# All adaLN modulation in the first stage, and three w_up slices loaded during the output projection

## What was changed

The first stage computes all 12 blocks of modulation. The own-token stage computes none: its buffers, loads and matmuls are gone, and its loads of x no longer stand behind loads of w_ada on SyncE's queue. The addition of 1 to the FFN's scale moves from behind the scan to the first stage. In the output projection GpSimd's queue gets the loads of w_up slices 0, 1 and 2, each when the H tiles in its place have been read (after the head norm of tiles 5, 10 and 15); after the projection only slices 3 and 4 are left.

```diff
--- before.py
+++ after.py
@@ -265,7 +265,7 @@
     wa = [ARENA32[:, A_HT // 2 + i * 4096:A_HT // 2 + (i + 1) * 4096].rearrange("p (k n) -> p k n", k=8) for i in range(2)]
     t_wa = [T("wa0"), T("wa1")]
     modrow = sb("modrow", [2, 512]); t_modrow = T("modrow")
-    for blk in range(4):
+    for blk in range(12):
         bi = blk % 2
         p.op("sp", lambda e, blk=blk, bi=bi: e.dma_start(
             out=wa[bi], in_=w_ada_d[:, blk * 512:(blk + 1) * 512].rearrange("(k p) n -> p k n", p=128)),
@@ -283,6 +283,7 @@
             in1=b_adaT[:, blk * 4:(blk + 1) * 4].unsqueeze(2).to_broadcast([128, 4, 2]), op=ALU.add),
             reads=[PT[2 + pbk], t_bada], writes=[t_mod])
     p.op("dve", lambda e: e.tensor_scalar_add(out=mod[:, 8:16, :], in0=mod[:, 8:16, :], scalar1=1.0), reads=[t_mod], writes=[t_mod])
+    p.op("dve", lambda e: e.tensor_scalar_add(out=mod[:, 32:40, :], in0=mod[:, 32:40, :], scalar1=1.0), reads=[t_mod], writes=[t_mod])
     fence0 = sb("fence0", [128, 1])
     p.op("dve", lambda e: e.memset(fence0[:], 0.0), writes=t_wa + t_hT_all)
     xt = [sb("xt%d" % i, [128, D]) for i in range(2)]
@@ -621,33 +622,8 @@
         p.op("sp", lambda e: e.dma_start(out=hT[:, :, 1 + i * 128:1 + (i + 1) * 128], in_=qk_d[i].rearrange("p (a b) -> p a b", a=8)),
              reads=[t_qkd[i]], writes=[t_hTt[i]], dma=t_hTt[i])
 
-    wa3 = [PA[:, 3088 + i * 1024:3088 + (i + 1) * 1024].rearrange("p (k n) -> p k n", k=8) for i in range(2)]; t_wa3 = [T("wa3_0"), T("wa3_1")]
-
-    def mod3_dma(qb):
-        sl_ = qb % 2
-        c0 = 2048 + qb * 128
-        p.op("sp", lambda e: e.dma_start(out=wa3[sl_], in_=w_ada_d[:, c0:c0 + 128].rearrange("(k p) n -> p k n", p=128)), writes=[t_wa3[sl_]], dma=t_wa3[sl_])
-
-    def mod3_tile(i):
-        for h2 in range(2):
-            qb = 2 * i + h2
-            for k in range(8):
-                p.op("pe", lambda e, k=k, h2=h2: e.matmul(PB[4][0:2, h2 * 128:(h2 + 1) * 128], lhsT=siluc[:, k, :], rhs=wa3[h2][:, k, :],
-                                                          start=(k == 0), stop=(k == 7)), reads=[t_wa3[h2], t_siluc], writes=[PT[4]])
-        p.op("act", lambda e: e.activation(out=modrow[:, 0:256], in_=PB[4][0:2, 0:256], func=AF.Copy), reads=[PT[4]], writes=[t_modrow])
-        for h2 in range(2):
-            p.op("pe", lambda e, h2=h2: e.transpose(PB[4][:, 256 + h2 * 2:256 + h2 * 2 + 2], modrow[0:2, h2 * 128:(h2 + 1) * 128], ident[0:2, 0:2]),
-                 reads=[t_modrow, t_cst], writes=[PT[4]])
-        p.op("dve", lambda e: e.tensor_tensor(out=mod[:, 16 + 2 * i:16 + 2 * i + 2, :], in0=PB[4][:, 256:260].rearrange("p (j v) -> p j v", v=2),
-                                              in1=b_adaT[:, 16 + 2 * i:16 + 2 * i + 2].unsqueeze(2).to_broadcast([128, 2, 2]), op=ALU.add),
-             reads=[PT[4], t_bada], writes=[t_mod])
-        if i + 1 < NT:
-            mod3_dma(2 * (i + 1)); mod3_dma(2 * (i + 1) + 1)
-
-    mod3_dma(0); mod3_dma(1)
     drain(gen_G(0))
     for i in range(NT):
-        mod3_tile(i)
         if i + 2 < NT:
             own_T(i + 2)
         drain(gen_Q(i), gen_G(i + 1) if i + 1 < NT else None)
@@ -758,7 +734,6 @@
 
     for j in range(NT):
         scan_pair(j)
-    p.op("dve", lambda e: e.tensor_scalar_add(out=mod[:, 32:40, :], in0=mod[:, 32:40, :], scalar1=1.0), reads=[t_mod], writes=[t_mod])
 
     A_WDN = 8 * 2 * DFF
     A_SP = A_WDN + NFC * D
@@ -828,8 +803,8 @@
 
     def loads_yaog(i):
         s2 = i % 2
-        p.op("sp", lambda e: e.dma_start(out=ya_in[s2][:], in_=ya_d[i]), reads=[t_yad[i]], writes=[t_ya_in[s2]] + t_wa3, dma=t_ya_in[s2])
-        p.op("sp", lambda e: e.dma_start(out=og_in[s2][:], in_=og_d[i]), reads=[t_ogd[i]], writes=[t_og_in[s2]] + t_wa3, dma=t_og_in[s2])
+        p.op("sp", lambda e: e.dma_start(out=ya_in[s2][:], in_=ya_d[i]), reads=[t_yad[i]], writes=[t_ya_in[s2]], dma=t_ya_in[s2])
+        p.op("sp", lambda e: e.dma_start(out=og_in[s2][:], in_=og_d[i]), reads=[t_ogd[i]], writes=[t_og_in[s2]], dma=t_og_in[s2])
 
     def loads_x(i):
         s2 = i % 2
@@ -881,9 +856,18 @@
     if NT > 2:
         loads_yaog(2)
     out_mm(0)
+    def wup_into_dead_H(k, h_tiles):
+        p.op("pool", lambda e: e.dma_start(out=w_up[:, k, :], in_=w_up_d[k * 128:(k + 1) * 128, :]), writes=[t_wup] + h_tiles, dma=t_wup)
+
     for i in range(NT):
         if i + 1 < NT:
             headnorm(i + 1)
+            if i + 1 == 5:
+                wup_into_dead_H(0, t_H[0:6])
+            elif i + 1 == 10:
+                wup_into_dead_H(1, t_H[5:11])
+            elif i + 1 == 15:
+                wup_into_dead_H(2, t_H[10:16])
             if i + 3 < NT:
                 loads_yaog(i + 3)
             out_mm(i + 1)
@@ -901,7 +885,7 @@
     t_fenceB = T("fenceB")
     newB = [t_ln2g, t_ln2b, t_g2bc, t_gT, t_fenceB]
     p.op("dve", lambda e: e.memset(fence[:], 0.0), writes=everything + newB)
-    for k in range(5):
+    for k in (3, 4):
         p.op("pool", lambda e, k=k: e.dma_start(out=w_up[:, k, :], in_=w_up_d[k * 128:(k + 1) * 128, :]), reads=[t_fenceB], writes=[t_wup], dma=t_wup)
     for k in range(14, NFC):
         p.op("pool", lambda e, k=k: e.dma_start(out=w_dn[:, k, :], in_=w_dn_d[k * 128:(k + 1) * 128, :]), reads=[t_fenceB], writes=[t_wdn], dma=t_wdn)
```

## What the kernel has to compute

```python
mod_x = jnp.einsum('bd,de->be', jax.nn.silu(c), w_ada[l]) + b_ada[l]      # w_ada: 1024 x 6144
mod_c = jnp.einsum('d,de->e', jax.nn.silu(c_ctx), w_ada[l]) + b_ada[l]
sh1, sc1, g1, sh2, sc2, g2 = jnp.split(mod_x[:, None, :], 6, axis=-1)
csh1, csc1, cg1, csh2, csc2, cg2 = jnp.split(mod_c, 6, axis=-1)
hc = ctx * (1 + csc1) + csh1                    # context: only the mLSTM's final state is used
_, _, ctx_state = mlstm_branch(einsum(hc, w_in[2 * GMLP_W:]), *mparams, zero_state(B))
hx = x * (1 + sc1) + sh1
px = jnp.einsum('bld,dn->bln', hx, w_in[l])
ya = gmlp_mix(px[..., :GMLP_W], px[..., GMLP_W:2 * GMLP_W], gmlp_ln_g[l], gmlp_ws[l], gmlp_bs[l])
hb, o_pre, _ = mlstm_branch(px[..., 2 * GMLP_W:], *mparams, ctx_state)
x = layer_norm(ALPHA * x + g1 * mixer_out(ya, hb, o_pre, mix_norm_g[l], w_out[l]), ln1_g[l], ln1_b[l])
f_x = conv_ffn(x * (1 + sc2) + sh2, w_up[l], ffn_conv_w[l], ffn_conv_b[l], w_down[l], rows)
x = layer_norm(ALPHA * x + g2 * f_x, ln2_g[l], ln2_b[l])
```

## Where the time went without the edit

| | |
|---|---|
| median of 3 executions | 3083.02 us (3077.14 to 3091.97) |
| profiled execution: its own time, its span | 3103.3 us, 3101.7 us (slowest core; the fastest 3061.4 us) |
| busy share PE, DVE, ACT, POOL | 53%, 40%, 34%, 10% |
| chain that ended last: DVE, PE, issue, DMA, ACT | 27%, 27%, 15%, 13%, 13% |
| mean GB/s in the first of 40 slices (77.5 us each) | 196 |
| w_ada, 4 loads of 2048 KB: median from issue to landing | 19.2 us |
| w_ada, 32 loads of 512 KB in the own-token stage | 5.2 us |
| w_up, 8 loads of 1344 KB | 12.3 us |

### Its profile

The page is one execution under the profiler, slowest core; times in us unless marked ns, Lnnn a source line. Parts: engine busy times, 40 slices in busy tenths (PEclk is TensorE's granted clock), DMA queues, the critical chain, the costliest instruction groups (busy, mean ns, idle before and its releaser), DMA issues.

```text
span 3101.7 us, 35641 instructions; the slowest of 8 cores (3061.4 to 3101.7 us)
## 1 busy us (share of the span) xinstructions
PE 1654.4 (53%) x9830; PEld 967.2 (31%) x9830; DVE 1252.2 (40%) x3274; ACT 1039.3 (34%) x2314; POOL 300.1 (10%) x266
## 2 busy tenths in 40 slices
PE   4145956938934454545455332213321777777775
PEld 0022523514412232323233221101111555454543
DVE  0122131140132323232323456537750566666666
ACT  0124514506422323333333463001101344444443
POOL 0200020030020000000000000022220011111111
PEclk9566967968956666666666555556665988898888
DMA  8301201202101121212121200632217000000000
GB/s 196 47 24 41 72 8 55 66 1 69 42 21 55 41 62 41 62 41 62 44 62 41 38 1 1 132 88 85 82 64 142 10 28 28 28 28 28 28 15 14
DMA packets 99821, 154.29 MB, mean 50 GB/s; under 512 B 28189, under 2 KB 61085, under 8 KB 98602
## 3 DMA queue, kind: packets, MB, share of 16 engines
q1 hardware_dynamic: 87802, 126.86, 13.2%
q0 software_dynamic: 11824, 25.15, 5.5%
HBM read 147.78 MB, written 29.36 MB: 57 GB/s over the span
## 4 chain that ended last, share of the span: by engine, by line
DVE 27%; PE 27%; issue 15%; DMA 13%; ACT 13%; POOL 2%; DVEq 2%; ACTq 0%; SPq 0%; POOLq 0%
PE pball L440 9%; DVE s_tcv L968 5%; DMA s_xt<-x 3%; PE pball L635 3%; DMA s_arena<-w_down 3%; PE pball L447 3%; ACT s_tcv L966 3%; DVE s_tcv L970 3%; PE pball L533 3%; DMA s_arena<-w_in 3%; DMA s_arena<-w_up 3%; PE pball L321 2%; DVEq L128 2%; DVE s_arena L592 2%; DVE s_pa L467 1%
## 5 line engine op out<-in xcount | busy, mean ns | idle before, releaser
L326 ACT ACTIVATE s_arena<-pball,s_mod 128x128 bf16<-128x128 f32 x544 | 249.7, 461 | 175.4 <-PE pball L321 127.8
L440 PE MATMUL pball<-s_arena 128*128 128x512 bf16 x1248 | 287.5, 388 | 7.7 <-ACT s_arena L326 6.8
L982 PE MATMUL pball<-s_arena 128*128 128x512 bf16 x672 | 178.5, 389 | 125.0 <-DVE s_arena L974 103.2
L966 ACT ACTIVATE s_tcv<-pball,s_fcb,s_fcw 128x256 f32<-128x256 f32 x336 | 183.8, 556 | 80.7 <-PE pball L954 74.7
L954 PE MATMUL pball<-s_arena 128*128 128x256 bf16 x1344 | 173.9, 287 | 63.8 <-DMA s_arena<-w_up 41.8
L445 DVE TENSOR_TENSOR s_arena<-pball,s_arena 128x512 bf16<-128x512 f32 x52 | 36.0, 692 | 425.4 <-ACT s_arena L444 329.4
L968 DVE SCALAR_TENSOR_TENSOR s_tcv<-pball,s_fcw,s_tcv 128x252 f32<-128x252 f32 x336 | 159.6, 475 | 104.2 <-ACT s_tcv L966 97.6
L582 PE MATMUL pball<-s_arena 128*128 128x130 bf16 x1024 | 115.5, 286 | 153.6 <-DVE s_arena L592 151.5
L954 PE MATMUL pball<-s_pa,s_arena 128*128 128x256 bf16 x1344 | 173.9, 287 | 30.6 <-ACT s_pa L940 30.6
L321 PE MATMUL pball<-s_cst,s_xt 128*128 128x128 f32 x544 | 100.2, 340 | 142.2 <-DMA s_xt<-x 96.9
L970 DVE SCALAR_TENSOR_TENSOR s_tcv<-pball,s_fcw,s_tcv 128x252 f32<-128x252 f32 x336 | 161.1, 480 | 35.1
(11 more groups left out here) (188 smaller groups left out, 2617.5 us busy)
## 6 DMA issues: line engine op xcount, KB each, us to landing
s_xt<-xo SPq DMA_DIRECT2D x48, 512.0 KB
s_xt<-x SPq DMA_DIRECT2D x32, 512.0 KB
s_pa<-w_ada SPq DMA_DIRECT2D x32, 512.0 KB, 5.2
s_arena<-w_up POOLq DMA_DIRECT2D x8, 1344.0 KB, 12.3
s_arena<-w_ada SPq DMA_DIRECT2D x4, 2048.0 KB, 19.2
x1s<-s_arena SPq DMA_DIRECT2D x16, 512.0 KB, 2.9
s_arena<-w_in POOLq DMA_DIRECT2D x8, 772.0 KB, 11.1
s_arena<-w_down POOLq DMA_DIRECT2D x21, 256.0 KB, 3.8
```

The lines of the kernel that those rows point to most:

```text
L326: p.op("act", lambda e, k=k, k4=k4, pbk=pbk: e.activation(out=hT[:, k, col0:col0 + nrows], in_=PB[pbk][:, k4 * 128:k4 * 128 + nrows], func ...
L440: p.op("pe", lambda e, i=i, j=j, k=k, n=n: e.matmul(PB[2][:], lhsT=hT[:, k, i * 128 + j:i * 128 + j + 128], rhs=Wk[:, j, k, :], start=(n = ...
L966: p.op("act", lambda e, ch=ch, Pv=Pv, tb=tb: e.activation(out=tcv[tb][:], in_=Pv, func=AF.Identity, bias=fcb[:, ch:ch + 1], scale=fcw[:, c ...
L982: p.op("pe", lambda e, tt=tt, hlf=hlf, bk=bk: e.matmul(PB[bk][:], lhsT=gTf[par][:, tt * 128:(tt + 1) * 128], rhs=w_dn[:, fc, hlf * 512:(hl ...
```

## A guess before measuring

The prediction took waits on transfers to bound the kernel at the three places changed: the start, the own-token stage and ahead of the FFN. Its terms, 63 - 138 - 37 + 3 = -109 us, gave 2974 us, range 2938 to 3010.

## On the chip

The edit saved 3.1% of the run time.

The kernel takes 2989.39 us (median of 9; 2982.85 to 3018.24) against 3090.65 us for the kernel before, timed beside it and before (median of 10). The ratio is 0.9686, with a 95% interval of 0.9656 to 0.9715: about 97 us or 3.1% less. The ratio leaves out executions in which part of the chip was disturbed, so it is not quite the quotient of the medians. The profiled execution took 2983.57 us, with a span of 2982.0 us.

The account below looks back on a forecast made before the run.

Parts of the forecast that it names:

- its sum of -109: Whole kernel: 63 us lost at the start, 138 and 37 won, 3 allowed for the prefetches, in all -109 us.
- Own-token stage, forecast 138: Own-token tiles: modulation matmuls go and x loads sooner, 9 us in each of 14 tiles, 6 in two: 138 us.
- the load would become shorter: Own-token stage: the load of x, without 1 MB of w_ada in flight, lands in 5 us instead of 7.60.
- Start, forecast +63: Start: modulation ends near 173, Wk follows on VectorE, and the first halo comes near 195, a loss of 63 us.
- the time of the eight more blocks: Start: 16.8 MB of w_ada at 196 GB/s take 86 us, and the rest of w_in adds about 12.
- VectorE's order would put Wk behind the last block: Start: VectorE runs in order, so Wk's 19 us and three multiplications follow modulation, putting the halo near 195.
- Wait for weights ahead of the FFN, forecast -37: Before the FFN: three w_up slices leave the gap of serial weight loads, about 37 us less.
- the 3 us allowed for them: Output projection: the w_up prefetches hide behind a VectorE-bound stage, at a cost of 3 us.

## Afterwards

### Why the prediction was nearly right, and which terms were off

The forecast was 109 us less, 2974 us in a range of 2938 to 3010; measured were 97 us less and 2989.39 us. It was right in direction and within its range, and 15 us too low. Where time would be won and where lost it had right. That its sum of -109 agrees with the stages' sum of -108 is luck: the own-token stage gained 21 us less than forecast, and the start lost 19 us less.

**Main cause.** The kernel became faster because the own-token stage lost 117 us (792.8 to 675.8, median of the cores), against 44 us more at the start. What went from TensorE's path there is read from the traces: 32 modulation matmuls in each of 16 tiles, 89 to 96 us in all (median 94); 9.8 us of waits for ScalarE's copy of their result; and 14 us of the wait for x, which was 75.5 to 97.7 us before (median 84) and 69.6 to 71.8 after.

But most of what these matmuls cost came from an order of two loads. The load of x stood on SyncE's queue behind the refill of the buffers that the matmuls read. The chain of waits of one tile before, on core 6:

```profile
1297.51 6.18 PE pball L635 x32
1303.76 0.38 SPq L629
1304.24 7.60 DMA s_xt<-x
```

The second refill (line 629) is issued when the last modulation matmul has ended, at 1303.69, and x behind it, so matmuls and load stood one after the other. With the load of x put ahead of the refill and nothing else changed, the stage took 686.3 us, 106.5 less, and the kernel 2972.01 us, with all modulation work still in place: 104 us less than before, and less than the change's own 2989.39. With the w_ada loads put back into the changed kernel ahead of x, without a reader, the stage took 729.7 us, so the transfers account for 54 of the 117 us as long as they stand ahead of x. The Trainium skill, "DMA: Bandwidth & Descriptors", section "Anatomy of one DMA — SWDGE (gpsimd) path", says that a DMA's semaphore wait happens on the issuing sequencer ahead of the dispatch. The trace agrees for SyncE's queue too: SyncE held x back until 1304.24, behind the refill that waited for its readers.

**Own-token stage, forecast 138, measured 117.** That the matmuls would go, and that the load would become shorter, was right. The size was too large in the second: the sum took 7.60 us per load of x from the slowest core and 5 us afterwards, about 2.6 us in each of 14 tiles, 36 us. The wait fell by 25 us on that core (96.9 to 71.8) and by 14 in the median, as the loads of the quickest core took 4.6 to 7.1 us before. The slowest core did gain 132.5 us (811.5 to 679.0), but the quickest, core 0, gained 106. The loads afterwards took 3.6 to 5.0 us on core 1.

What the forecast did not ask is what this remaining wait costs: it also costs the clock. After the change TensorE still waits 70 us for x, and the transposes behind the wait take 421 ns, at a granted clock of 0.50 where it was read; with the load ahead of the refill and the modulation matmuls over it the wait is 0.8 to 3.8 us, the clock at that point 1.00 and a transpose 273 ns. Whether the 70 us can go in the changed kernel too is open: there x stands behind the store and the load of the finished tile's q and k on the same queue, and no run issued it earlier. The swap together with the prefetch of w_up was not run either; from the two single runs, 2972 less 33, an estimate is 2939 us.

**Start, forecast +63, measured +44.** The term that was mis-sized is the time of the eight more blocks: 98 us, as a transfer of 16.8 MB at 196 GB/s and 12 us more for the rest of w_in. They took 77 to 90 us (median 82), and the last modulation add came at 154 in the median of the cores (147.9 to 163.6), not at 173. Two things were wrong in it. The rate was the mean of the first slice of 77.5 us, which has slower stretches (185, 183, 237 and 171 GB/s in its four stretches of 20 us, core 6); the second slice ran at 229 to 246. And at that rate the blocks were hardly a wait for transfers any more: TensorE waited for w_ada only 5 to 16 us between 74 and 165 us. On core 5 the last six blocks came without any wait for it:

```profile
97.40 7.03 PE L275 MATMUL pball<-s_arena,s_siluc 128*2 128x512 f32 x16
105.42 0.38 PE L279 MATMUL pball<-s_cst,s_modrow 2*128 2x2 f32 x4 [0.99 <-ACT s_modrow L277]
105.73 7.03 PE L275 MATMUL pball<-s_arena,s_siluc 128*2 128x512 f32 x16
```

A block there is 7.03 us of matmuls, 0.99 us of waiting for ScalarE's copy of the result and its transpose, 8.3 us in all; eight of them are an estimated 67 us that faster loads could not have shortened. That VectorE's order would put Wk behind the last block, and the first halo 22 us behind it, was right: with Wk and a GpSimd memset moved ahead of the last blocks, the first halo came 17 us and the kernel's end 18 us earlier (2968.05 against 2985.74 us).

**Wait for weights ahead of the FFN, forecast -37, measured -34.** Right. The prefetch alone, on the kernel before, gave 33 us (ratio 0.9893), and the three loads hid entirely: the projection took 370.1 us against 370.6, so the 3 us allowed for them were not needed.

**From sum to metric.** The stages' medians add up to -108, the metric moved by 97. The sum is of single executions, and which core is slowest changes from one to the next: the kernel before had a slowest core of 3101.7 us in the profiled execution and a lowest time of 3077.14.

### What to carry to other kernels

When a wait for a small load ends a stage's chain, look at what stands in front of that load on its queue before taking work away: a refill that waits for its readers holds back every load behind it, and swapping two issues took 106 us from the stage, where removing the work took 117 and cost 44 elsewhere. Before added work is priced by the bytes that it loads, ask which engine would fill the time if the loads were quick enough: here it was TensorE, at 8.3 us a block. Work that is moved to the front of a kernel also pushes back what stands behind it on each in-order engine, so move the independent part of that ahead of it. Price a term from the median core as well as from the slowest, since the spread between cores was part of what the change removed.

### What the runs showed of the hardware

- TensorE's work in the gap was partly free. With the modulation matmuls kept and x on time, transposes ran at 273 ns and the stage's projections at a mean of 341 ns; without them and waiting for x, 421 and 379 ns. The granted clock in the five us from the transposes on was 1.00 and 0.50. So the run with the swapped loads had 88 us of modulation matmuls and 9.8 us of waits for their result that the changed kernel has not, yet its stage was only 10.5 us longer (686.3 against 675.8): the wait for x was some 68 us shorter, and at the higher clock the projections took 118.7 us against 139.3 and the transposes 0.8 us less in each tile; some 10 us of new waits for ScalarE took part of that back.
- A VectorE operation of 0.18 us took 8.68 to 9.16 us on the eight cores while GpSimd ran a multiplication and two memsets back to back. The Trainium skill, "SBUF — State Buffer", section "SBUF: two separate sides", describes a port pair that GpSimd and some VectorE operations take as an exclusive lock for a whole instruction. The trace agrees, and shows the wait lasting over several GpSimd instructions in a row; that it was this port is the page's explanation, which no run here tested.
- Eight cores loading 2 MB blocks together reached 229 to 246 GB/s each over a slice of some 74.5 us. The last add came between 147.9 and 163.6 us, a spread of 16 us over the whole start. Why some cores load more slowly was not tried.
